# Position bias of an eight-core encoder layer: table loaded in four transfers of 128 rows instead of sixteen of 16 rows, with a new order of the front

**Profile.** The page is one execution under the profiler, slowest core; times in us unless marked ns, Lnnn a source line. Parts: engine busy times, 40 slices in busy tenths (PEclk is TensorE's granted clock), DMA queues, the critical chain, the costliest instruction groups (busy, mean ns, idle before and its releaser), DMA issues.

```text
span 269.3 us, 7597 instructions; the slowest of 8 cores (264.5 to 269.3 us)
## 1 busy us (share of the span) xinstructions
PE 248.2 (92%) x2042; PEld 146.8 (54%) x2042; DVE 181.4 (67%) x455; ACT 180.1 (67%) x462; POOL 147.0 (55%) x201
## 2 busy tenths in 40 slices
PE   0489869999999999999999999899999999999991
PEld 0276655565556555556575765565545555455650
DVE  5671356386787667788585656777684669888866
ACT  2556666978946486676696765678586488667552
POOL 2364233556886689575078591515177455614583
PEclk9999989999999999999999999999999999999998
DMA  5999999916897829578995849999936377379634
GB/s 142 301 304 315 275 245 328 314 57 154 253 349 244 229 44 276 120 167 178 234 83 108 100 122 274 227 146 224 216 62 167 39 215 157 64 213 218 237 125 187
DMA packets 55258, 51.94 MB, mean 193 GB/s; under 512 B 40561, under 2 KB 43282, under 8 KB 55218
## 3 DMA queue, kind: packets, MB, share of 16 engines
q1 hardware_dynamic: 54400, 51.20, 75.9%
q10 hardware_dynamic: 818, 0.27, 0.4%
HBM read 33.48 MB, written 8.54 MB: 156 GB/s over the span
## 4 chain that ended last, share of the span: by engine, by line
PE 84%; DMA 5%; SPq 5%; issue 2%; DVE 2%; ACT 1%; POOL 1%; DVEq 0%; ACTq 0%; POOLq 0%
PE ring L586 38%; PE ring L673 20%; PE sS L615 8%; DMA sb_slots<-x_ext 5%; PE ob L638 4%; SPq L430 4%; PE ring L562 3%; PE ring L542 2%; PE ring L553 2%; PE ring L625 2%; PE ring L646 1%; PE ring L656 1%; SPq L439 1%; PE ob L590 1%; DVE sb_xb L792 1%
## 5 line engine op out<-in xcount | busy, mean ns | idle before, releaser
L586 PE MATMUL ring<-sb_hT,sb_Win_b 128*128 128x512 bf16 (+4 forms) x608 | 111.6, 334 | 0.1
L760 ACT ACTIVATE sb_P<-sb_sc,sb_nm 128x385 bf16<-128x385 f32 x128 | 77.9, 610 | 38.3 <-DVE sb_nm L833 29.9
L833 DVE CUSTOM_DVE_ANT_0 sb_sc<-sS,sb_B 128x385 f32<-128x385 f32 x128 | 66.3, 555 | 31.0 <-PE sS L615 19.0
L586 PEld LDWEIGHTS ring<-sb_hT,sb_Win_b 128*128 128x128 bf16 x608 | 53.7, 98 | 45.3 <-issue 1.1
L673 PE MATMUL ring<-sb_Wout_b,sb_G 128*128 128x512 bf16 x256 | 60.5, 379 | 0.1
L673 PEld LDWEIGHTS ring<-sb_Wout_b,sb_G 128*128 128x128 bf16 x256 | 24.1, 98 | 25.2 <-issue 0.4
L1038 POOL TENSOR_TENSOR sb_slots<-sb_os,sb_slots 128x1024 f32<-128x1024 f32 x14 | 33.3, 2391 | 0.0
L615 PE MATMUL sS<-sb_kz,sb_qT 128*128 128x384 bf16 x128 | 32.2, 330 | 0.0
L932 POOL TENSOR_SCALAR sb_r<-sb_ms 128x1 f32<-128x1 f32 x15 | 4.5, 300 | 48.3 <-ACT sb_junk L766 48.2
L766 ACT ACTIVATE sb_junk<-ring 128x512 bf16<-128x512 f32 x32 | 18.9, 589 | 13.0 <-PE ring L673 11.7
L695 ACT ACTIVATE sb_junk<-sb_slots 128x1024 bf16<-128x1024 f32 x18 | 19.0, 1054 | 8.3 <-DMA sb_slots<-x_ext 8.0
(11 more groups left out here) (96 smaller groups left out, 331.9 us busy)
## 6 DMA issues: line engine op xcount, KB each, us to landing
sb_slots<-x_ext SPq DMA_DIRECT2D x34, 512.0 KB, 5.5
y<-sb_slots SPq DMA_DIRECT2D x14, 512.0 KB, 4.0
sb_slots<-w_in SPq DMA_DIRECT2D x8, 512.0 KB, 10.7
sb_slots<-w_out SPq DMA_DIRECT2D x8, 512.0 KB, 7.5
sb_Wout_b<-w_in SPq DMA_DIRECT2D x4, 512.0 KB, 14.0
sb_G<-w_in SPq DMA_DIRECT2D x4, 512.0 KB, 11.4
sb_B<-tab_scr SPq DMA_DIRECT2D x16, 68.0 KB, 8.3
sb_os<-w_in SPq DMA_DIRECT2D x2, 512.0 KB, 13.0
```

The lines of the kernel that those rows point to most:

```text
L586: m = pe.matmul(bank(tok)[:, off:off + m_], lhsT=Win_b[:, dk, wcol:wcol + 128], rhs=hT[:, dk, col:col + m_], start=(dk == 0), stop=(dk == 7))
L760: act.activation(out=P[:, (n - 1) % 3, 31 + 385 * g:416 + 385 * g], in_=sc[:, g, :], func=AF.Exp, bias=nm[:, g:g + 1], scale=-1.0, accum_o ...
L833: dve.tensor_tensor_reduce(out=sc[:, g, :], in0=sS[:, g, 0:385], in1=Bf[:, bias0(c, g):bias0(c, g) + 385][:, ::-1], scale=-1.0, scalar=3e3 ...
```

**Starting point.**

| what | value |
|---|---|
| time before, median of 3 runs | 269.33 us (268.14 to 269.34) |
| profiled execution, its own time | 270.4 us |
| its slowest core (core 1), span | 269.3 us |
| spans of the 8 cores | 264.5 to 269.3 us |
| TensorE busy | 248.2 us (92%) |
| VectorE, ScalarE, GpSimd busy | 181.4, 180.1, 147.0 us |
| DMA | 51.94 MB, mean 193 GB/s |

**Task.**

```python
def banded_attention(q, k, v, rel_bias, sink):
    ...
    s = jnp.einsum('bnqkgd,bnskd->bnkgqs', qb, kw).astype(jnp.float32) * scale
    rel = (kj - BLOCK) - qi
    bias = rel_bias.astype(jnp.float32)[t5_bucket(rel)]
    ...
    s = jnp.where(valid[None, :, None, None], s + bias[None, None], NEG)
    sk = sink.astype(jnp.float32).reshape(1, 1, N_KV_HEADS, Q_PER_KV, 1, 1)
    m = jnp.maximum(jnp.max(s, axis=-1, keepdims=True), sk)
    p = jnp.exp(s - m)
    p = p / (jnp.sum(p, axis=-1, keepdims=True) + jnp.exp(sk - m))
    ...

def reference(x, pre_norm_g, w_in, rel_bias, attn_sink, pool_w, pool_scale, w_out, post_norm_g):
    ...
        h = rmsnorm(x, pre_norm_g[l])
        proj = jnp.einsum('bsd,de->bse', h, w_in[l])
        q, k, v, g_a, u_p, g_p = jnp.split(proj, splits, axis=-1)
        a = banded_attention(q, k, v, rel_bias, attn_sink[l]) * jax.nn.silu(g_a)
        p = multiscale_pool(u_p, pool_w[l], pool_scale[l]) * jax.nn.silu(g_p)
        mixed = jnp.einsum('bse,ed->bsd', jnp.concatenate([a, p], axis=-1), w_out[l])
        x = x + rmsnorm(mixed, post_norm_g[l])
```

**Modification.** The heads lie 400 values apart in the scratch, as in B, instead of 512. The row written per head is 400 values long and holds -1e30 outside the band, and a second, small write puts 112 values of -1e30 ahead of each copy. So B is read in four transfers of all 128 rows by 800 values (the last 784), and the fill of B by VectorE is gone. The sinks are written by VectorE right before the first and the third head pair, behind the bias transfers of that half. ORDER is new up to the line of qk.3.0 (the same pieces, placed otherwise), and so is FRONT, where four bias transfers stand for sixteen.

```diff
--- before.py
+++ after.py
@@ -30,7 +30,7 @@
 NSLOT = 6
 RING_HT = 12
 RING_V = 12
-TAB_COPY = 8 * 512 + 128
+TAB_COPY = 8 * 400 + 128
 
 
 
@@ -65,22 +65,22 @@
 
 
 ORDER_TEXT = """
-warm.8.0 xr.0 xq.0 xq.1 xs.0 xs.1 xs.2 xt.0 xt.1 xs.3 xq.2 xq.3 warm.8.1 xt.2 xt.3 xs.4 xr.1 xr.2 warm.8.2 xq.4 xr.3 cast.0 warm.8.3 xr.4 cast.1
-    cast.2 k.0 xt.4 bias cast.3 cast.4 v.0 qj.0 cast.5 xs.5 xq.5 qj.1 qj.2 xr.5 qj.3 xr.6 xr.7 warm.8.4 xt.5 warm.8.5 warm.12.6 q.0.0 xs.6 xs.7 q.0.1
-    xq.6 xq.7 xr.8 xq.8 warm.12.7 q.0.2 q.0.3 xs.8 xt.6 k.1 xt.7 xt.8 xq.9 v.1
-qk.0.0 q.1.0 xs.9
-qk.0.1 xt.9 xr.9 pt.0.0 q.1.1 cast.6 cast.7
-qk.0.2 cast.8 k.2 pv.0.0 q.1.2 cast.9
-qk.0.3 q.1.3
-qk.1.0 pt.0.1 pt.0.2 edge u.0.0
-qk.1.1 uh pt.0.3 pt.1.0 pv.0.1
-qk.1.2 u.0.1 cast.10 wa.0.0.0 u.0.2 pv.0.2 cast.11 cast.12 cast.13 cast.14 yt.0.0 pt.1.1 pv.0.3 u.0.3 on.0
-qk.1.3 wa.0.1.0 wa.0.1.1 yt.0.1 pt.1.2 ga.0.0
-qk.2.0 wa.0.2.0 wa.0.2.1 wa.0.2.2 gate.ga.0.0 ga.0.1 pv.1.0
-qk.2.1 pt.1.3 cast.15 cast.16 cast.17 yt.0.2 ga.0.2 ga.0.3 wa.0.3.0 wa.0.3.1 wa.0.3.2 gate.ga.0.1
-qk.2.2 gate.ga.0.2 wout.0 gate.ga.0.3 gate.gp.0.0 pt.2.0 pt.2.1 gp.0.0 gp.0.1 wa.0.3.3 pv.1.1
-qk.2.3 wout.1 pp.0.0 post.0.0 post.0.1 gate.gp.0.1 yt.0.3 pv.1.2 u.1.0 on.1 v.2 wout.2 uc.1 pv.1.3
-qk.3.0 gp.0.2 wout.3 wout.4 post.0.2 dt.3.0 pp.0.1 dt.3.1 pv.2.0 pt.2.2 pt.2.3 pv.2.1
+xr.0 xr.1 xq.0 bias xq.1 xq.2 warm.8.0 warm.8.1 xs.0 xs.1 xs.2 xt.0 xs.3 xt.1 xt.2 xq.3 xt.3 xr.2 xr.3 warm.8.2 warm.8.3 cast.0 cast.1 xq.4 xr.4
+    cast.2 k.0 xs.4 v.0 cast.3 cast.4 cast.5 xt.4 qj.0 qj.1 xs.5 xs.6 warm.8.4 qj.2 qj.3 warm.8.5 warm.12.6 xq.5 xq.6 q.0.0 xt.5 xs.7 xr.5 xr.6 xr.7
+    xr.8 q.0.1 xq.7 xq.8 q.0.2 warm.12.7 q.0.3 xt.6 xs.8 k.1 xt.7 v.1 xq.9 xt.8 xr.9
+qk.0.0 q.1.0 q.1.1 cast.6 xs.9
+qk.0.1 cast.7 xt.9 q.1.2
+qk.0.2 cast.8 k.2 cast.9 pt.0.0
+qk.0.3 q.1.3 pt.0.1 pt.0.2
+qk.1.0 u.0.0 uh
+qk.1.1 edge u.0.1 pv.0.0 pt.0.3 pt.1.0 cast.10 cast.11 cast.12 wa.0.0.0 pv.0.1 cast.13
+qk.1.2 yt.0.0 pv.0.2 on.0 wa.0.1.0 wa.0.1.1 u.0.2 pt.1.1
+qk.1.3 cast.14 pv.0.3 yt.0.1 wa.0.2.0 u.0.3 wa.0.2.1 wa.0.2.2 ga.0.0 pt.1.2
+qk.2.0 ga.0.1
+qk.2.1 pv.1.0 gate.ga.0.0 pt.1.3 cast.15 cast.16 cast.17 yt.0.2 ga.0.2 gate.ga.0.1
+qk.2.2 gate.ga.0.2 gate.ga.0.3 gate.gp.0.0 ga.0.3 wa.0.3.0 pt.2.0 gp.0.0 pt.2.1 wa.0.3.1 wa.0.3.2 wa.0.3.3 wout.0 wout.1
+qk.2.3 pp.0.0 wout.2 wout.3 yt.0.3 gp.0.1 post.0.0 pv.1.1 pv.1.2 uc.1 pv.1.3 v.2 on.1
+qk.3.0 gp.0.2 wout.4 post.0.1 post.0.2 gate.gp.0.1 dt.3.0 pp.0.1 u.1.0 dt.3.1 pv.2.0 pt.2.2 pt.2.3 pv.2.1
 qk.3.1 wa.1.0.0 wa.1.1.0 wa.1.1.1 yt.1.0 u.1.1 gp.0.3 gate.gp.0.2 gate.gp.0.3 ot.0 pv.2.2 on.2 u.1.2 pv.2.3
 qk.3.2 ga.1.0 pp.0.2 ga.1.1 yt.1.1 xq.10 post.0.3 wout.5 wa.1.2.0 ot.1 pv.3.0 pv.3.1 wa.1.2.1 wa.1.2.2 gate.ga.1.0
 qk.3.3 xq.11 xr.10 pp.0.3 yt.1.2 dt.3.2 ga.1.2 post.1.0 u.1.3 xq.12 xs.10
@@ -239,8 +239,8 @@
 LOAD_NO = {t: i for i, t in enumerate(LOADS)}
 
 FRONT_TEXT = """
-slot.0 slot.1 slot.2 slot.3 slot.4 early.0 early.1 early.2 early.3 early.4 early.5 slot.5 slot.6 slot.7 slot.8 bias.0 bias.1 bias.2 bias.3 slot.9 bias.4 bias.5 bias.6 bias.7
-    early.6 bias.8 bias.9 bias.10 bias.11 bias.12 bias.13 early.7 bias.14 bias.15 early.8 poolw.0 early.9
+slot.0 slot.1 slot.2 slot.3 slot.4 early.0 early.1 early.2 early.3 early.4 early.5 slot.5 slot.6 slot.7 slot.8 bias.0 bias.1 slot.9 early.6 bias.2
+    bias.3 early.7 early.8 early.9 poolw.0
 """
 FRONT = [token(word) for word in FRONT_TEXT.split()]
 N_FRONT = sum(kind == "slot" for kind, i in FRONT)
@@ -291,8 +291,8 @@
 
 SEMS = """ld_e ld_gpre ld_sink ld_small ld_late ld_post scr hank0 hank1 os0 os1 pe_group
 act_warm act_tab act_sq act_cast act_k act_v act_q act_u act_tanh act_exp act_sqo act_root
-dve_b dve_zero dve_kz dve_xb dve_hT dve_gate dve_uh dve_sc dve_pT dve_res dve_rden dve_on dve_cat dve_yT dve_post dve_out dve_rc dve_s15 dve_root
-pool_ident pool_mrow pool_small pool_tab pool_edge pool_rc pool_poolw pool_mneg pool_bias pool_cast pool_wout pool_xb pool_uc pool_win
+dve_sink dve_zero dve_kz dve_xb dve_hT dve_gate dve_uh dve_sc dve_pT dve_res dve_rden dve_on dve_cat dve_yT dve_post dve_out dve_rc dve_s15 dve_root
+pool_ident pool_mrow pool_small pool_tab pool_edge pool_rc pool_poolw pool_mneg pool_cast pool_wout pool_xb pool_uc pool_win
 pool_e8 pool_ey pool_res pool_r0 pool_rstd pool_r2 pool_rstd2""".split() + [f"ld{i}" for i in range(NSLOT)] + [f"lw{i}" for i in range(EARLY)] + [f"sp_pT{i}" for i in range(NPT)] + ["oh0", "oh1"]
 
 
@@ -448,10 +448,9 @@
 
         def load_bias(i):
 
-            k, rows = i // 8, i % 8 * 16
-            c0 = 112 - rows
-            sp.dma_start(out=B[rows:rows + 16, 4 * k:4 * k + 4, c0:c0 + 272],
-                         in_=bass.AP(tab_scr.tensor, k * 2048 + 128, [[TAB_COPY, 16], [512, 4], [1, 272]])).then_inc(sig[f"hank{k}"], 16)
+            w = 784 if i == 3 else 800
+            sp.dma_start(out=Bf[:, 800 * i:800 * i + w],
+                         in_=bass.AP(tab_scr.tensor, 16 + 800 * i, [[16, 8], [TAB_COPY, 16], [1, w]])).then_inc(sig[f"hank{i // 2}"], 16)
 
         def store(t):
             src = slot(("rs", t))
@@ -479,8 +478,7 @@
             elif kind == "early":
                 load_w_in(i, early[i], f"lw{i}")
             elif kind == "bias":
-                sp.wait_ge(sig["scr"], 16)
-                sp.wait_ge(sig["dve_b"], 1)
+                sp.wait_ge(sig["scr"], 32)
                 load_bias(i)
             elif kind == "poolw":
                 sp.dma_start(out=poolw_f, in_=poolw_d.rearrange("g c d -> c g d")).then_inc(sig["ld_late"], 16)
@@ -702,7 +700,8 @@
                     act.copy(out=tab[:, 127:384], in_=ring[:, 0, 127:384]).then_inc(sig["act_tab"], 1)
                     act.wait_ge(sig["pool_tab"], 2)
                     act.wait_ge(sig["act_tab"], 1)
-                    act.dma_start(out=bass.AP(tab_scr.tensor, 128, [[TAB_COPY - 1, 16], [512, 8], [1, 288]]), in_=tab[:, 112:400]).then_inc(sig["scr"], 16)
+                    act.dma_start(out=bass.AP(tab_scr.tensor, 128, [[TAB_COPY - 1, 16], [400, 8], [1, 400]]), in_=tab[:, 112:512]).then_inc(sig["scr"], 16)
+                    act.dma_start(out=bass.AP(tab_scr.tensor, 16, [[TAB_COPY - 1, 16], [1, 112]]), in_=tab[0:16, 0:112]).then_inc(sig["scr"], 16)
             elif kind == "cast" and "act" in CAST_BY[tok[1]]:
                 landed(act, tok)
                 act.wait_ge(sig["ld_gpre"], 16)
@@ -740,7 +739,7 @@
             elif kind == "u":
                 s, c = tok[1], tok[2]
                 if s == 0 and c == 0:
-                    act.wait_ge(sig["scr"], 16)
+                    act.wait_ge(sig["scr"], 32)
                 if s:
                     act.wait_ge(sig["pool_uc"], s)
                 act.wait_ge(sig["pe_group"], GROUP[tok])
@@ -779,7 +778,6 @@
         dve = nc.vector
         for g in range(2):
             dve.memset(kz[64 - 64 * g:128 - 64 * g, g, :], 0.0).then_inc(sig["dve_kz"], 1)
-        dve.memset(B[:], NEG).then_inc(sig["dve_b"], 1)
         dve.memset(sS[:, 0, 0:1], 0.0).then_inc(sig["dve_zero"], 1)
         dve.memset(sS[:, 1, 384:385], 0.0).then_inc(sig["dve_zero"], 1)
         for tok in ORDER:
@@ -809,7 +807,7 @@
                 dve.scalar_tensor_tensor(out=G[s % 2][:, c + (4 if which == "gp" else 0), :], in0=tt[:, (n - 1) % 2, :], scalar=1.0, in1=bank(tok[1:]), op0=ALU.add, op1=ALU.mult
                                          ).then_inc(sig["dve_gate"], 1)
             elif kind == "uh":
-                dve.wait_ge(sig["scr"], 16)
+                dve.wait_ge(sig["scr"], 32)
                 dve.wait_ge(sig["pe_group"], GROUP[tok])
                 dve.tensor_copy(out=upT[:, :, 0:16], in_=bank(tok)[:, 0:64].rearrange("p (c e) -> p c e", c=4)).then_inc(sig["dve_uh"], 1)
             elif kind == "yt":
@@ -823,9 +821,13 @@
                 b, c = tok[1:]
                 n = NTH[tok]
                 if n in (1, 3):
-                    dve.wait_ge(sig[f"hank{n // 2}"], 128)
-                if n == 1:
-                    dve.wait_ge(sig["pool_bias"], 2)
+                    k = n // 2
+                    dve.wait_ge(sig[f"hank{k}"], 32)
+                    if k == 0:
+                        dve.wait_ge(sig["ld_sink"], 32)
+                    dve.tensor_copy(out=B[:, 4 * k:4 * k + 2, 384], in_=sinkb[:, 2 * k:2 * k + 2]).then_inc(sig["dve_sink"], 1)
+                    dve.tensor_copy(out=B[:, 4 * k + 1:4 * k + 3, 399], in_=sinkb[:, 4 + 2 * k:6 + 2 * k]).then_inc(sig["dve_sink"], 1)
+                    dve.wait_ge(sig["dve_sink"], 2 * k + 2)
                 for g in range(2):
                     if n > 1:
                         dve.wait_ge(sig["act_exp"], 2 * (n - 2) + g + 1)
@@ -908,8 +910,8 @@
         pool.tensor_copy(out=ident[:], in_=identf).then_inc(sig["pool_ident"], 1)
         pool.memset(ones1[:], 1.0).then_inc(sig["pool_mneg"], 1)
         pool.memset(nhalf[:], -0.5).then_inc(sig["pool_small"], 1)
-        pool.memset(tab[:, 112:127], NEG).then_inc(sig["pool_tab"], 1)
```

(6 more changed lines are left out.)

**Outcome.** The kernel now needs 1.8% more time.

The changed kernel takes 273.76 us (median of 4 runs, 272.78 to 274.24), the kernel before 268.74 us beside it (267.62 to 269.34). The ratio is 1.0178, 95% interval 1.0139 to 1.0217. That is 4.8 us; the two medians lie 5.0 us apart. Some executions of these kernels run in a second, slower state at a lower granted clock, and all ratios here compare fast executions with fast ones. All eight cores moved: the spans of the profiled executions were 264.5 to 269.3 us and are 268.6 to 273.2 us. The slowest core is core 1 in both.

A forecast was written before the change was run, and what follows sets the result against it. One stream of transfers was taken to bound the front, before about 42 us. Gap -1.3, clock -0.3, x tiles -0.4, scratch and sinks +0.3 summed to -1.7 us: 267.6 us, range 265.8 to 269.9.

The forecast's parts named there:

- filling a gap in TensorE's work: Before the transpose of token tile 8, TensorE idles 1.35 us; the 16 matmuls of v.1 placed there save up to 1.3 us.
- the one stream of transfers: Front of the kernel: the transfers bound it, with the DMA share at or above 1.0 in all three windows.
- strongest way to a slower end: Bias halves and last u weights queue behind 0.5 MB more, holding VectorE and TensorE: 271.0 us; slower had chance 0.15.
- the price of the bias in the stream: Bias loads: 0.5 MB more costs +1.7 us at 313 GB/s; larger pieces should win back a deficit of about 0.7 MB.
- x tiles 6 to 8 landing sooner: Front transfers: these tiles are issued ahead of the bias and should land a little sooner, -0.4 us.
- the change acts only before about 42 us: From about 42 us TensorE is busy almost without a gap, so the end moves as much as that stretch's start.
- The granted clock of 0.80 and 0.85: After the TensorE gaps on this core, 0.6 and 0.75 us are lost; fewer gaps may give back -0.3 us.
- The larger scratch writes and the sinks on VectorE: Scratch writes grow from 144 to about 207 KB in two transfers, and VectorE writes the sinks itself: +0.3 us.

**Why the prediction was wrong.**

The forecast was 267.6 us, faster by 1.7 us, with 1.3 us from filling a gap in TensorE's work; the kernel came out at a ratio of 1.0178, 4.8 us slower.

The main cause of the measured outcome is that the four bias transfers are carried by only 8 of the 16 DMA engines, because their source is written with a slowest dimension of 8. Their packets take 98.5 us of DMA engine time, 12.3 us on each of 8 engines, where the sixteen old transfers took 83.5 us, 5.2 us on each of 16. Loads behind them are held up: SyncE needs 8.0 us (mean of the cores) to hand over three loads of weights, the DMA share falls to 0.61 on core 1 while loads wait to go, and TensorE, idle for 0.1 us between 40 and 60 us before, is idle there for 3.4 us, waiting for x tile 9 and then for the last weights of the u projection. With the source written as 16 groups of 8 instead of 8 groups of 16, the same bytes and values, the ratio fell from 1.0178 to 1.0063, 3.1 us of the 4.8, the handing over took 4.9 us and the idle time was 1.2 us. Tile 9 is the smaller part of it: it came 1.0 us sooner with that line, of 4.4 us that it was late. With the old order of the work in both, the same line took the ratio from 1.0208 to 1.0125 and the idle time from 3.7 to 1.0 us. The Trainium skill, page "DMA: Bandwidth & Descriptors", section "Why a DMA increments its semaphore by 16 and not by 1", states the rule that leads to this: the largest number up to 16 that divides the slowest dimensions of both sides. The counts agree, at most 8 or 9 of these packets at a time for 0.3 us or more, against 12 to 15 with the other pattern.

Point by point:

- That the one stream of transfers bounds the front was right. The forecast even named a strongest way to a slower end: the third head pair and the weights of u queue behind the bias and hold the engines, 271.0 us (its own 269.3 and 1.5 make 270.8). It gave a slower end a chance of 0.15, and as the reason the 0.5 MB, which can be no more than the part that is left once all 16 engines carry the bias.
- The step that failed is the price of the bias in the stream. The forecast saw 245 GB/s while the small transfers pass and 313 GB/s without them, took the deficit for a cost of small pieces, let larger pieces win it back, and booked -0.4 us for x tiles 6 to 8 landing sooner. The stream with the large pieces in it ran slower: on core 1 at 182 GB/s in 34 to 38 us and 159 GB/s in 46 to 50 us, before at 246 and 341 GB/s; mean of the cores 221 and 267 GB/s, before 235 and 353. The square sum of tile 8 started at 34.4 us, mean of the cores, before at 33.7: 0.7 us later, not 0.4 sooner. A packet of 3200 bytes took 192 ns, one of 1088 bytes 82 ns, so the bytes per ns rose only from 13 to 17, while there were 1.5 times as many bytes and half as many engines.
- That the change acts only before about 42 us, and that TensorE is busy almost without a gap from there, failed with it. Between 20 and 40 us TensorE's idle time hardly changed, 2.4 us before and 2.6 us after; the loss stands between 40 and 60 us. The sum had no term for x tile 9 (41.4 us, before 37.0), nor for the weights of u. Tile 9 had been moved behind 800 KB of bias instead of 272 KB.
- Filling the gap: 16 matmuls that need only earlier tiles were put ahead of the transpose of tile 8, and the idle time before that transpose fell from 1.35 to 0.47 us on core 1. The gap had stood on all cores (0.75 to 1.58 us). But the gain was not there to be had: with the new order and the sixteen old loads the ratio is 1.0004 (0.9974 to 1.0035), the first head pair starts 0.4 us sooner, not 1.3, and TensorE now waits 0.37 to 0.72 us for the transposed tile 8 where those matmuls had covered it. Its idle time from 20 to 40 us is 2.5 us, before 2.4: it moved and did not go away.
- The granted clock of 0.80 and 0.85 between 35 and 45 us stood on core 1 alone; the other seven cores of the same execution show 1.00. The -0.3 us for it had one core behind it.
- The larger scratch writes and the sinks on VectorE, +0.3 us together, were priced too low if the sinks alone reached the end: 0.87 to 0.89 us pass on every core from the first sink write to the first work on scores. How much of it reached the end was not isolated. Issuing the small scratch write first left the ratio at 1.0073, but it moved the first bias load by only 0.4 us, so the later landing of the scratch as a whole stays a candidate.

What stays open is the last 0.6%, 1.7 us, that the kernel with the bias on 16 engines loses to the one before. The new order is not it (1.0004). Tile 9 is still late there (40.4 us, against 38.2 with the sixteen loads and the same order), and on five of the eight cores TensorE waits 0.7 to 1.3 us for the last weights of u. Four candidates were not isolated by a run: the bias packets take 116 us there against 86 us with the sixteen loads and the same order, 1.9 us more on each of 16 engines, which is of the right size; the scratch lands and the bias starts later (24.2 against 22.4 us); tile 9 stands behind 800 KB of bias, not 544; and the sinks delay VectorE.

**What to carry to other kernels.**

Fewer and larger transfers are not cheaper if their shape leaves engines out. When a transfer is given another shape, look at the slowest dimension of both sides, and write the same bytes so that 16 divides it; a DMA share well under 1 while the issuing queue is blocked is the sign in a profile. Price a transfer in a saturated front by the time on its busiest engine, not by its bytes. And before a gap goes into a sum, ask what the work that fills it covered where it stood: here the wait came back behind the next transpose.

**What was not expected of the hardware.**

- A transfer on half the engines holds up the handing over of later ones. SyncE needed 8.0 us, mean of the cores, for three loads of w_in into G behind the bias; with 16 engines for the same bytes 4.9 us, and with the sixteen small loads and the same order 1.8 us. The time from issue to landing tells nothing of this: 18.1 us with 8 engines and 18.9 us with 16 on core 1 (before 11.4 us).
- The time of a packet was not fixed: the same 512 bias packets took 98.5 us together on 8 engines and 116 us on 16, and still the kernel was faster by 3.1 us on 16.
- After a stretch with 0.98 us of TensorE work in 4 us, the granted clock was 0.65 on average in the 4 us behind it, so part of them at 1.2 and part at 2.4 GHz; that was core 1 of the changed kernel with the old order. How little work goes with a fall is not settled here: in the kernel before, core 1 had 2.09 us of work between 34 and 38 us and a clock of 0.57 in the 4 us behind, while core 0 had 2.18 us and stayed at 1.00.
